# Moving the panel and w2 buffers of a decoder layer to multiples of 2048 bytes in SBUF

### Which function is being tuned?

```python
mods = (c_act @ w_ada[l] + b_ada[l]).astype(h.dtype)
(sh1, sc1, gt1, sh2, sc2, gt2, sh3, sc3, gt3) = jnp.split(mods, 3 * N_SUBLAYERS, axis=-1)

u = modulate(h, sh1, sc1)
f = swiglu(u, ffn1_w1[l], ffn1_w3[l], ffn1_w2[l])
h = layer_norm(DEEPNORM_ALPHA * h + FFN_RESIDUAL_WEIGHT * (1.0 + gt1[:, None, :]) * f,
               ln1_g[l], ln1_b[l])

u = modulate(h, sh2, sc2)
z = u @ w_in[l] + b_in[l]
...
y = jnp.concatenate([a, m], axis=-1) @ w_out[l] + b_out[l]
h = layer_norm(DEEPNORM_ALPHA * h + (1.0 + gt2[:, None, :]) * y, ln2_g[l], ln2_b[l])

u = modulate(h, sh3, sc3)
f = swiglu(u, ffn2_w1[l], ffn2_w3[l], ffn2_w2[l])
h = layer_norm(DEEPNORM_ALPHA * h + FFN_RESIDUAL_WEIGHT * (1.0 + gt3[:, None, :]) * f,
               ln3_g[l], ln3_b[l])
```

### What does the change do?

The seven small tensors of vectors and statistics (1536 bytes for each partition) are laid first, and the next address is rounded up to a multiple of 2048 (18432). The panel slots, the high buffers, the inputs and the rows follow as before; all their sizes are multiples of 2048. The w2 buffers, and the tensors of the mixing stage that share their place, now follow directly on `c_row`, and `gated`, `gt_hi`, `gt_lo`, `tables` and `ones` stand behind them. Sizes, instructions, waits and the order of the loads stay as they are.

```diff
+    vec = at("vec", [P, NV], f32)
+    mods = at("mods", [P, 9 * KC], f32)
+    coef = at("coef", [P, 3, 2, KC], f32)
+    keep = at("keep", [P, 2, 2, KC], f32)
+    sinks = at("sinks", [P, 2 * NH], f32)
+    stats = at("stats", [P, 18], f32)
+    small = at("small", [P, 8 + 2 * 28 + KC], f32)
+    cur[0] = (cur[0] + 2047) // 2048 * 2048
     raw_at = cur[0]
     raw = [at(f"raw{s}", [P, KC, H], f32) for s in range(RAW)]
...
-    gated = at("gated", [P, 2, 2 * P], f32)
-
-    gt_hi = [at(f"gt_hi{i}", [P, 2, P], f32r) for i in range(2)]
-    gt_lo = [at(f"gt_lo{i}", [P, 2, P], f32r) for i in range(2)]
-    tables = at("tables", [P, NT], f32)
-    vec = at("vec", [P, NV], f32)
-    ones = at("ones", [P, P], f32)
-    mods = at("mods", [P, 9 * KC], f32)
-    coef = at("coef", [P, 3, 2, KC], f32)
-    keep = at("keep", [P, 2, 2, KC], f32)
-    sinks = at("sinks", [P, 2 * NH], f32)
-    stats = at("stats", [P, 18], f32)
-    small = at("small", [P, 8 + 2 * 28 + KC], f32)
...
     cur[0] = max(cur[0], end)
+    gated = at("gated", [P, 2, 2 * P], f32)
+
+    gt_hi = [at(f"gt_hi{i}", [P, 2, P], f32r) for i in range(2)]
+    gt_lo = [at(f"gt_lo{i}", [P, 2, P], f32r) for i in range(2)]
+    tables = at("tables", [P, NT], f32)
+    ones = at("ones", [P, P], f32)
```

### What does the profiler show before the change?

The page is one execution under the profiler, slowest core; times in us unless marked ns, Lnnn a source line. Parts: engine busy times, 40 slices in busy tenths (PEclk is TensorE's granted clock), DMA queues, the critical chain, the costliest instruction groups (busy, mean ns, idle before and its releaser), DMA issues.

```text
span 400.2 us, 4525 instructions; the slowest of 8 cores (395.6 to 400.2 us)
## 1 busy us (share of the span) xinstructions
PE 364.1 (91%) x1658; PEld 285.5 (71%) x1658; DVE 321.9 (80%) x507; ACT 201.5 (50%) x312; POOL 7.0 (2%) x16
## 2 busy tenths in 40 slices
PE   3336999999999999999999999999899999989993
PEld 1315478888888888888888888855577888768871
DVE  0547884795659978878899999997699999989967
ACT  2114374444346334453615538277388777677440
POOL 0000000000000000000000030000000000010000
PEclk9986999999999999999999999999999999999997
DMA  7999999889999899998989998998999999989701
GB/s 200 327 298 355 298 342 337 321 283 331 328 339 346 286 317 341 328 321 299 312 297 309 332 308 300 331 316 303 311 345 319 314 329 345 335 285 296 265 0 52
DMA packets 14119, 120.06 MB, mean 300 GB/s; under 512 B 1489, under 2 KB 2513, under 8 KB 6034
## 3 DMA queue, kind: packets, MB, share of 16 engines
q1 hardware_dynamic: 13634, 118.33, 89.2%
q0 software_dynamic: 464, 1.45, 1.4%
HBM read 119.25 MB, written 0.52 MB: 299 GB/s over the span
## 4 chain that ended last, share of the span: by engine, by line
PE 75%; DVE 10%; DMA 10%; ACT 2%; issue 1%; SPq 1%; POOL 0%; DVEq 0%; ACTq 0%
PE ps L461 14%; PE ps L463 14%; PE ps L462 14%; PE ps L500 8%; PE ps L502 7%; PE ps L501 7%; DMA raw<-up 7%; DMA w_raw<-down 3%; PE ps L636 3%; DVE low L355 3%; DVE piece L966 2%; PE ps L487 2%; DVE w_lo L944 1%; PE ps L644 1%; PE ps L659 1%
## 5 line engine op out<-in xcount | busy, mean ns | idle before, releaser
L461 PE MATMUL ps<-high,u_hi 128*128 128x512 f32 (+1 forms) x296 | 119.3, 403 | 11.9 <-DVE low L355 10.3
L355 DVE TENSOR_TENSOR low<-raw,high 128x1024 fp32r<-128x1024 f32 (+1 forms) x100 | 115.3, 1198 | 10.7 <-ACT high L739 10.4
L463 PE MATMUL ps<-high,u_lo 128*128 128x512 f32 (+1 forms) x296 | 115.5, 390 | 0.0
L462 PE MATMUL ps<-low,u_hi 128*128 128x512 f32 (+1 forms) x296 | 115.2, 389 | 0.0
L739 ACT ACTIVATE high<-raw 128x1024 fp32r<-128x1024 f32 (+1 forms) x100 | 97.6, 1035 | 4.2 <-DMA raw<-up 4.0
L966 DVE SCALAR_TENSOR_TENSOR piece<-piece,c_row 128x1024 f32<-128x1024 f32 x72 | 84.9, 1220 | 15.5 <-DMA piece<-ada 15.5
L461 PEld LDWEIGHTS ps<-high,u_hi 128*128 128x128 f32 x296 | 56.0, 189 | 26.2 <-DVE low L355 11.3
L463 PEld LDWEIGHTS ps<-high,u_lo 128*128 128x128 f32 x296 | 55.9, 189 | 12.2
L462 PEld LDWEIGHTS ps<-low,u_hi 128*128 128x128 f32 x296 | 56.2, 190 | 10.5
L500 PE MATMUL ps<-w_hi,gt_hi 128*128 128x512 f32 (+1 forms) x154 | 56.4, 366 | 2.4 <-DVE gt_lo L953 2.4
L944 DVE TENSOR_TENSOR w_lo<-w_raw,w_hi 128x1024 fp32r<-128x1024 f32 x40 | 47.1, 1220 | 11.5 <-ACT w_hi L749 11.5
(11 more groups left out here) (119 smaller groups left out, 248.3 us busy)
## 6 DMA issues: line engine op xcount, KB each, us to landing
raw<-up SPq DMA_DIRECT2D x22, 2048.0 KB, 16.0
piece<-ada SPq DMA_DIRECT2D x17, 2048.0 KB, 15.1
w_raw<-down SPq DMA_DIRECT2D x20, 1024.0 KB, 9.3
raw<-w_in SPq DMA_DIRECT2D x2, 2048.0 KB, 17.3
raw<-w_out SPq DMA_DIRECT2D x2, 2048.0 KB, 14.3
piece<-ada SPq DMA_DIRECT2D x4, 512.0 KB, 32.5
piece<-down SPq DMA_DIRECT2D x2, 1024.0 KB, 13.5
h<-x_rows SPq DMA_DIRECT2D x2, 512.0 KB, 11.9
```

Of the source, the lines that this page charges most:

```text
L355: eng.tensor_tensor(low[s][:, k, 0:n], raw[s][:, k, 0:n], high[w % HIGH][:, k, 0:n].bitcast(f32), ALU.subtract).then_inc(low_ok, 1)
L461: pe.matmul(out, x_h, high[hs][:, k, 0:n], start=(k == 0), stop=False)
L462: pe.matmul(out, x_h, low[ls][:, k, 0:n], start=False, stop=False)
L463: mm = pe.matmul(out, x_l, high[hs][:, k, 0:n], start=False, stop=(k == last))
```

### How long did it take before?

| | before |
|---|---|
| median of 3 executions | 401.2 us (400.93 to 401.75) |
| profiled execution, its own time | 402.14 us |
| its span on the slowest core | 400.2 us (the eight: 395.6 to 400.2) |
| TensorE busy | 364.1 us (91%) |
| VectorE busy | 321.9 us (80%) |
| ScalarE busy | 201.5 us (50%) |
| load queue, share of the 16 DMA engines | 89.2% |
| moved | 120.06 MB, mean 300 GB/s |

### What happened to the run time?

Faster: a run takes 0.65% less time than it did.

The changed kernel is faster by 0.65%: the ratio to the kernel before is 0.9935, 95% interval 0.991 to 0.9959. On the 401.8 us median of the kernel before in that comparison this is 2.6 us. Six of its twelve executions took 398.61 to 400.43 us; the other six (419.85 to 448.87 us) fell into a slower state of the chip, with a lower granted clock on some cores, and the ratio leaves them out.

What follows compares the result with a forecast made beforehand. TensorE and the load engines were taken as close to full, any load gain bounded by a 38.9 us chain. 401.2 minus 0.4 (loads) minus 0 (engines) gave 400.8 us, range 398.9 to 402.1.

Steps and rivals of the forecast that it cites:

- I see no stall there that a new address could remove: At the engines, a moved address changes no rate; TensorE where full has 1.3 us of gaps; gain 0.
- VectorE: VectorE's splits of a panel and of w2 take 1219 and 1220 ns at different remainders, so addresses gain nothing there.
- The loads: Panel and w2 loads in the 38.9 us chain: 1% better rate likeliest, about 0.4 us; 5% would give 399.3.
- The way to the other side: Loads and engine reads meeting slow 450 down matmuls by 5 ns: 2.2 us, 403.4 us; chance of slower 0.18.

### Why the prediction came near the time and had the wrong reason

**The main cause.** The change made TensorE's w2 products start 227 ns apart instead of 233 in the first SwiGLU. From its first to its last w2 product, with TensorE full, that SwiGLU took 166.5 us on core 0 before and 164.5 after; counted from start to start, its w2 products took 61.20 us and then 59.63, the panel products between them 100.46 and then 100.08. Each w2 product streams 512 columns of w2 while the weights of the next product, a gated tile, are loaded. Before the change w2 stood 416 and the gated tiles 128 bytes past a multiple of 2048; the change put both on a multiple. Both moves are needed: with w2 alone back at 416 the products were 233.9 ns apart and the stretch 166.2 us, with the gated tiles alone back at 128 they were 232.9 ns apart and the stretch 166.1 us. With both at 416 the products came back to 227 ns from the tenth in a row on. What counts is thus where the two stand to each other, and not that either is aligned. The panels' smaller share comes from the turn from w2 to panel products: the first seven intervals behind it took 231.8 ns in the mean before, with the panels at 128 and w2 at 416, and 227.0 after, with both at 0. The rest of the gain, 0.6 of 2.6 us by the whole time, is not assigned: cores differ by more than that in when their first w2 product starts (62.9 to 64.8 us before, 62.0 to 64.1 after). The whole times of the kernels with one half undone can't show the loss, as their chips fell to a clock of 0.81 before the end; it is shown in the stretch at full clock.

**The time.** 400.8 us was forecast, from 398.9 to 402.1, with no change within 0.2% as the likeliest outcome at 0.48. The measured ratio of 0.9935 makes 398.6 us of the 401.2 before and 399.2 us of the 401.8 that the larger set of executions gave. The time lies at the low edge of the range, and the outcome was the one that had got 0.34. That it lies there is luck: the low edge stood for faster loads, which didn't come, and the gain came from TensorE, which had been put at nothing.

**"I see no stall there that a new address could remove."** This step failed. It was said of all engines, shown for VectorE (1219 and 1220 ns at two different remainders), and carried over to TensorE because its busy time was 133.69 of 135.00 us. A full engine was taken for an engine at its fastest. In the trace of before the starts already told otherwise: panel products mostly 227 ns apart, w2 products of the same 512 columns 233 ns, for 24 in a row without a gap. Both are products of 128x512 with a new weight load each. What the runs showed in place of "no stall" is 6 to 7 ns on each w2 product, which an address took away and another address brought back.

**VectorE.** This part held: 1218 ns at both splits after the change.

**The loads.** A load rate 1% better was put into the sum at 0.4 us. It didn't come: the load queue's packets took 90.5% of the 16 engines' span against 89.2%, the panels' median time to landing went from 16.0 to 16.9 us and that of a w2 block from 9.3 to 10.9 us. That a faster TensorE gives buffers back earlier, and so asks for more at a time when the engines are at 0.97 to 0.99 already, would fit this, but is not tested. The Trainium skill, page "DMA: Bandwidth & Descriptors", section "How a descriptor splits into AXI transactions", says of reads that a descriptor which doesn't start at a multiple of 256 bytes begins at the multiple below and spends beats of 32 bytes on what it doesn't use. If the same held for the written end, which the change moved, a 16 KB row that starts 128 bytes past a multiple would take 516 beats instead of 512, an estimate of 0.8% from that page. The trace shows no gain of that kind.

**The way to the other side.** 5 ns on each recorded w2 product, 2.2 us, had been set down as the way to a slower kernel, from loads and reads that meet in one place. The products and the size were near what was measured, by chance, and the sign was wrong: w2 and the panels at one remainder cost nothing (227 ns), and what counts is the place of TensorE's own two operands, the streamed one and the weights.

**Why not more.** The second SwiGLU has 85.0 us between its first and last w2 product before and 85.1 after. It makes two thirds of its w2 products in pieces of 256 columns, twelve in a row, with six of 512 columns behind them. On core 0, counted from start to start, 124 products of 256 columns took 14.66 us before and 15.03 after, 60 of 512 columns 13.98 and 13.88, and the panel products between them 50.36 and 50.29. So the address that is good for 512 columns is slightly bad for 256, and the products of 512 columns gain only 1.7 ns each here, against 6 in the first SwiGLU. Six in a row may be too few to get beyond a slow start: in the first SwiGLU of the changed kernel the second to seventh panel intervals behind 128-column transposes take 230.8 ns as well, and the later ones 227.

### What carries over to other kernels?

Where an engine is full, compare the starts of its neighbouring instructions with those of another group of the same shape in the same trace: 233 against 227 ns is a loss that neither the busy time nor the waits show. When such a difference shows and the shapes are equal, try the addresses, and of both operands: in a run of products with new weights each, place the weights at the same remainder of 512 bytes as what is streamed, which here was worth 6 ns of 233 and could be had or lost by moving either. Streams that take turns gain from one remainder too: the first panel products behind a w2 step fell from 231.8 to 227.0 ns. Measure it for each width, since the second SwiGLU, with its products of 256 columns, gained nothing.

### What did the runs show of the hardware?

TensorE's rate in a stream of products with a new weight load each depends on SBUF addresses, 227 to 234 ns for 512 columns, with the load overlapped in every case (188 ns each, before and after). The Trainium skill, page "TensorE: Matmul & The Clock Gate", section "Step-by-step: what each phase is for", says that loading the next weights takes no read bandwidth from the running matmul, through a read port of its own. Here the measurement decides against that, as far as these products go: moving only the weights by 128 bytes took w2 products from 227.0 to 232.9 ns. Where in the chip the two meet is not shown.

Sorted by the distance of the streamed operand from the weights modulo 512 bytes, the settings part once ten products of one kind have run in a row: distance 0 gave 226.7 to 227.1 ns with both operands at 0, 128 or 416 past a multiple of 2048, and 160, 288, 384 and 416 gave 232.3 to 234.1, but 320 gave 229.1. So the distance is a way to sort what was measured and not a known rule, and 256 columns behave differently.

A row of products at distance 0 is slower at its start when something else stands in front of it. In the changed kernel the second to seventh panel intervals behind the transposes of 128 columns took 230.8 ns in the mean. Behind a stream at another remainder it is the same: with the panels at 0 and both operands of w2 at 416, the first seven w2 intervals behind a panel took 231.1 ns, against 226.7 with all at 0. Why this takes several products to settle is not shown.
